# Later plan for the first groups, casts ahead of need, and row buffers by tile

**Profile.** The page is one execution under the profiler, slowest core; times in us unless marked ns, Lnnn a source line. Parts: engine busy times, 40 slices in busy tenths (PEclk is TensorE's granted clock), DMA queues, the critical chain, the costliest instruction groups (busy, mean ns, idle before and its releaser), DMA issues.

```text
span 1710.0 us, 28559 instructions; the slowest of 8 cores (1691.4 to 1710.0 us)
## 1 busy us (share of the span) xinstructions
PE 1505.8 (88%) x8680; PEld 831.0 (49%) x8680; DVE 984.0 (58%) x2066; ACT 634.8 (37%) x1169; POOL 172.9 (10%) x329
## 2 busy tenths in 40 slices
PE   3385999999999998889999969999999988868997
PEld 2253545454545554456565525555454444434554
DVE  2747756546575766756484734867485848262222
ACT  1123443414343434433435333343435343234234
POOL 2301111110000010000001111110002000000000
PEclk9676999999999999989999989999999999878999
DMA  9954499999955425883327999784334533325332
GB/s 177 189 105 179 123 214 223 233 248 205 197 175 192 165 99 167 262 266 127 130 87 185 228 219 231 171 285 168 129 137 147 198 136 108 123 91 195 126 112 86
DMA packets 99516, 292.21 MB, mean 171 GB/s; under 512 B 8614, under 2 KB 39338, under 8 KB 90538
## 3 DMA queue, kind: packets, MB, share of 16 engines
q1 hardware_dynamic: 49242, 191.55, 32.8%
q0 software_dynamic: 36048, 47.45, 20.1%
q10 hardware_dynamic: 14080, 51.39, 9.1%
HBM read 264.87 MB, written 79.76 MB: 202 GB/s over the span
## 4 chain that ended last, share of the span: by engine, by line
PE 65%; DMA 12%; DVE 9%; issue 8%; ACT 4%; POOL 1%; DVEq 0%; SPq 0%; another core or an unknown queue 0%; ACTq 0%; POOLq 0%
PE ps L602 23%; PE ps L587 19%; PE ps L472 8%; PE ps L555 7%; DMA W<-w_ff 5%; DVE acc L1012 4%; DMA Win<-w_in 2%; PE ps L492 2%; DMA x_d<-xF 2%; DVE xs L1050 1%; PE ps L564 1%; DMA W<-w2b 1%; DMA y<-xF 1%; PE ps L465 1%; PE ps L542 1%
## 5 line engine op out<-in xcount | busy, mean ns | idle before, releaser
L602 PE MATMUL ps<-W,ab 128*128 128x512 bf16 x2176 | 509.9, 387 | 24.8 <-DMA W<-w_ff 12.0
L1012 DVE SCALAR_TENSOR_TENSOR acc<-Greg,cA,acc 128x256 f32<-128x256 f32 (+1 forms) x1080 | 447.1, 468 | 3.1 <-DVE CX L936 2.4
L602 PEld LDWEIGHTS ps<-W,ab 128*128 128x128 bf16 x2176 | 212.7, 99 | 282.2 <-issue 55.6
L842 ACT ACTIVATE ab<-ps 128x512 bf16<-128x512 f32 (+1 forms) x320 | 170.3, 533 | 416.5 <-PE ps L587 369.2
L1078 DVE TENSOR_TENSOR xF<-ps,xF 128x512 f32<-128x512 f32 x272 | 185.5, 687 | 205.1 <-PE ps L602 204.7
L587 PE MATMUL ps<-h2B,W 128*128 128x320 bf16 (+1 forms) x1536 | 265.1, 329 | 9.1 <-ACT ab L842 9.1
L472 PE MATMUL ps<-hT,Win 128*128 128x256 bf16 (+1 forms) x2016 | 236.2, 275 | 37.5 <-DMA Win<-w_in 14.0
L587 PE MATMUL ps<-h2A,W 128*128 128x512 bf16 x1024 | 247.6, 394 | 8.7 <-DMA W<-w_ff 6.2
L472 PEld LDWEIGHTS ps<-hT,Win 128*128 128x128 bf16 x2016 | 194.0, 101 | 83.6 <-issue 45.4
L587 PEld LDWEIGHTS ps<-h2B,W 128*128 128x128 bf16 x1536 | 151.3, 99 | 107.4 <-issue 13.8
L830 ACT ACTIVATE ab<-ab 128x512 bf16<-128x512 bf16 (+1 forms) x320 | 176.3, 562 | 0.0
(11 more groups left out here) (127 smaller groups left out, 980.9 us busy)
## 6 DMA issues: line engine op xcount, KB each, us to landing
W<-w1b SPq DMA_DIRECT2D x48, 1024.0 KB, 5.6
W<-w2b SPq DMA_DIRECT2D x96, 512.0 KB, 5.7
x_d<-xB SPq DMA_DIRECT2D x34, 512.0 KB, 3.0
xF<-x_d ACTq DMA_DIRECT2D x34, 512.0 KB, 6.7
W<-w_ff POOLq DMA_DIRECT2D x16, 1024.0 KB, 21.8
W<-w_ff POOLq DMA_DIRECT2D x32, 512.0 KB, 20.0
w1b<-W SPq DMA_DIRECT2D x16, 1024.0 KB, 11.4
w2b<-W SPq DMA_DIRECT2D x32, 512.0 KB, 11.0
```

The source lines that it names most:

```text
L602: ins = h.matmul(ps[b][:], lhsT=ab[:, k, t * 128:(t + 1) * 128], rhs=w2slot(p, q, k)[:, hf * 512:(hf + 1) * 512], start=k == 0, stop=k == 7)
L842: h.activation(out=ab[:, j, o:o + n], in_=ps[unit_bank(key)][:, :n], func=AF.Relu).then_inc(*tick("a_rl", key))
L1012: ins = h.scalar_tensor_tensor(out=acc[:, c, :n], in0=gsrc(gg, c, k), scalar=bcw(l, k, c), in1=acc[:, c, :n], op0=ALU.mult, op1=ALU.add)
```

**Starting point.**

- median of 3 runs: 1718.65 us (1714.06 to 1718.89)
- profiled execution: 1711.62 us
- its span on the slowest core: 1710.0 us (all cores 1691.4 to 1710.0)
- TensorE (PE) busy: 1505.8 us, 88%
- VectorE (DVE) busy: 984.0 us, 58%
- ScalarE (ACT) busy: 634.8 us, 37%
- mean granted clock, slowest core: 0.939
- feed-forward matmuls, L602: 509.9 us
- feed-forward matmuls, L587: 265.1 us and 247.6 us
- long convolution on DVE, L1012: 447.1 us
- longest wait of a decode group's convolution for its history (L1008): 17.8 us
- DMA traffic: 292.21 MB, mean 171 GB/s

**Task.**

```python
for l in range(DEPTH):
    # prompt (xp) and decode tokens (xs) alike:
    z = rmsnorm(x, norm1_g[l]) @ w_in[l]      # 1024 -> 2304, cut into u, v, a, g, b, c, x
    ya = gelu(u) * (tril(W_s) @ layernorm(gelu(v)) + bias)      # 128-position chunks, 8 heads
    xb = concat(hist_b, a * sigmoid(g))       # 30 rows of history; zeros for the prompt
    yb = silu(layernorm(causal_dwconv(xb, b_conv_w) + b_conv_b))  # width 31
    yc = b * causal_dwconv(concat(hist_c, c * x), c_conv_w)     # width 3
    x = x + concat(ya, yb, yc) @ w_out[l]
    x = x + square(relu(rmsnorm(x, norm2_g[l]) @ w_ff1[l])) @ w_ff2[l]  # 1024 -> 4096 -> 1024
y = rmsnorm(x, norm_f_g)
```

**Patch.** The plan's first feed-forward time goes from 132 to 156, the window of group 0 from (0, 80) to (12, 90) and that of group 1 from (50, 80) to (67.5, 90); the preparation steps are moved with them. The load of `Wout`, the first feed-forward casts and the second layer's preparation loads wait for projections of group 0. The last two quarters of layer 1's feed-forward weights are cast from HBM to HBM during layer 0, and piece 4 reloads them. `xs[0]` held the first norm's rows and `xs[1]` the second norm's; now `xs[i]` holds tile i's rows for both norms. The history of the decode group is loaded in two halves, and its convolution goes through one channel block and then the other.

```diff
-CAST = (0, 4)
+def cast(p, q):
+    return p == 0 or (p == 4 and q < 2)
-FT = [132.0]
+FT = [156.0]
-    WINDOW[0] = (0.0, 80.0)
-    WINDOW[1] = (50.0, 80.0)
+    WINDOW[0] = (12.0, 90.0)
+    WINDOW[1] = (67.5, 90.0)
 def due(gg, f):
+    if gg == 1 and f < 0.15:
+        return 36.0 + f / 0.15 * 34.0
...
 pe_prep, act_prep, dve_prep (spatial weights of layer l, then decode preparation)
-                yield 32.0 + 30.0 * l
+                yield 46.0 + 30.0 * l
-                    yield 68.0 + 4 * l + 2 * hg
+                    yield 60.0 + 37 * l + 6 * hg
-                    yield 84.0 + 5 * l + s4
+                    yield 96.0 + 24 * l + 3 * s4
...
 pe_mixer
-                    ins = h.transpose(pb[...], xs[0][:, c * 128:(c + 1) * 128], identb[:])
+                    ins = h.transpose(pb[...], xs[i][:, c * 128:(c + 1) * 128], identb[:])
 (the same in the transposes of the second norm, from xs[1] to xs[i])
...
 load_xA
-                    yield (due(gg, -0.3) if gg > 1 else due(gg, 0.0) - 6.0) + i
+                    yield (due(gg, -0.3) if gg > 1 else 24.0 if gg else -8.0) + i
...
 dve_mixer, first norm (the second norm alike, with e_t2)
-                if i == 1:
-                    h.wait_ge(*at("e_t1", (gg, 0)))
-                elif gg > 0:
-                    h.wait_ge(*at("e_t1", (gg - 1, tiles(gg - 1) - 1)))
-                h.scalar_tensor_tensor(out=xs[0][:], ...)
+                if i in read_by:
+                    h.wait_ge(*at(*read_by[i]))
+                read_by[i] = ("e_t1", (gg, i))
+                h.scalar_tensor_tensor(out=xs[i][:], ...)
...
 long_conv
-                for k in range(31):
-                    for c in range(2):
+                order = [(k, c) for c in range(2) for k in range(31)] if samp else [(k, c) for k in range(31) for c in range(2)]
...
 pool_weights
-            yield 20.0
+            yield 28.0
+            h.wait_ge(*at("e_p", (0, "zg")))
             (the two loads of Wout)
-                            yield 50.0
+                            yield 46.0
+                            h.wait_ge(*at("e_v", (0, 0)))
             (the first feed-forward casts)
...
 pool_cast
+            for q in (2, 3):
+                for b in range(2):
+                    yield FT[2] - 30.0 + 70.0 * (2 * q - 4 + b)
+                    h.dma_start(out=w1b[1, 2 * q + b]..., in_=w_ff1[1, :, c0:c0 + 512]...)
+                    for i in (2 * b, 2 * b + 1):
+                        yield FT[2] - 5.0 + 70.0 * (2 * q - 4 + b) + 25.0 * (i % 2)
+                        h.dma_start(out=w2b[1, 4 * q + i]..., in_=w_ff2[1, r0:r0 + 256, :]...)
...
 sp_prep
-                yield 1.0 + 40 * l
+                yield 1.0 + 49 * l
+                if l == 1:
+                    h.wait_ge(*at("e_v", (0, 0)))
                 (the loads of Wm[l] and of the bias)
-            yield 74.0
+            yield 100.0
-            yield 80.0
+            yield 112.0
-            yield 96.0
+            yield 140.0
...
 sp_mixer, decode group
+                h.wait_ge(*at("v_conv", (gg - 2, 30, 1)))
+                h.wait_ge(*at("a_halo", gg - 1))
+                h.dma_start(out=GS[:, 0, 0:480], in_=gs_d[l][:, 0:480])
                 yield due(gg - 1, 0.70)
                 h.wait_ge(*at("v_conv", (gg - 1, 30, 1)))
                 h.wait_ge(*at("e_st", (l, "gp")))
-                h.dma_start(out=GS[:, :, 0:480], in_=gs_d[l]...)
+                h.dma_start(out=GS[:, 1, 0:480], in_=gs_d[l][:, 480:960])
...
 sp_weights
-                        yield 112.0 if (p, q) == (0, 0) else UNITS[p, q, 1, 4 * b, 0][0]
+                        yield 146.0 if (p, q) == (0, 0) else UNITS[p, q, 1, 4 * b, 0][0]
 sp_reload: reloads are made wherever not cast(p, q); that of piece 4, quarter 2 waits for d_cast
```

More of the change, by code:

```diff
@@ L420, in pe_prep @@
                 ins.then_inc(*tick("e_prep", ("bp", l)))
-            yield 66.0
+            yield 58.0
             h.wait_ge(*at("p_sel", 1))
@@ L432, in pe_prep @@
                     ins.then_inc(*tick("e_prep", ("sel", l, hg)))
+                    yield 63.0 + 37 * l + 6 * hg
                     claim(h, 1, "v_bd", (l, hg))
@@ L464, in pe_mixer @@
                 for c in range(8):
-                    ins = h.transpose(pb[:, c * 128:(c + 1) * 128], xs[0][:, c * 128:(c + 1) * 128], identb[:])
+                    ins = h.transpose(pb[:, c * 128:(c + 1) * 128], xs[i][:, c * 128:(c + 1) * 128], identb[:])
                 ins.then_inc(*tick("e_t1", (gg, i)))
@@ L526, in pe_mixer @@
                     yield due(gg, 0.5 + 0.02 * s)
+                    h.wait_ge(*at("d_gs0", l))
+                    h.wait_ge(*at("d_gs1", l))
                     h.wait_ge(*at("v_glu", gg))
@@ L563, in pe_mixer @@
                 for c in range(8):
-                    ins = h.transpose(pb[:, c * 128:(c + 1) * 128], xs[1][:, c * 128:(c + 1) * 128], identb[:])
+                    ins = h.transpose(pb[:, c * 128:(c + 1) * 128], xs[i][:, c * 128:(c + 1) * 128], identb[:])
                 ins.then_inc(*tick("e_t2", (gg, i)))
@@ L583, in pe_ff @@
                                 h.wait_ge(*at("a_t2", (gg, i)))
-                        h.wait_ge(*at("d_%s1_%d" % ("w" if p in CAST else "v", j // 4), (p, q)))
+                        h.wait_ge(*at("d_%s1_%d" % ("w" if cast(p, q) else "v", j // 4), (p, q)))
                         claim(h, b, "a_rl", key)
@@ L600, in pe_ff @@
                                 u = (p * 4 + q) * 4 + k // 2
-                                h.wait_ge(*at("d_%s2_%d" % ("w" if p in CAST else "v", u % NW2), u))
+                                h.wait_ge(*at("d_%s2_%d" % ("w" if cast(p, q) else "v", u % NW2), u))
                             ins = h.matmul(ps[b][:], lhsT=ab[:, k, t * 128:(t + 1) * 128], rhs=w2slot(p, q, k)[:, hf * 512:(hf + 1) * 512],
@@ L685, in act_prep @@
                 for hg in range(2):
-                    yield 33.0 + 30.0 * l
+                    yield 47.0 + 30.0 * l
                     h.wait_ge(*at("e_prep", ("ws", l, hg)))
@@ L691, in act_prep @@
                 for hg in range(2):
-                    yield 69.0 + 4 * l + 2 * hg
+                    yield 61.0 + 37 * l + 6 * hg
                     h.wait_ge(*at("e_prep", ("sel", l, hg)))
@@ L698, in act_prep @@
                 for s4 in range(4):
-                    yield 85.0 + 5 * l + s4
+                    yield 97.0 + 24 * l + 3 * s4
                     h.wait_ge(*at("e_prep", ("gs", l, s4)))
@@ L854, in act_ff @@
                                  accum_out=st[:, 32 + 4 * t:33 + 4 * t]).then_inc(*tick("a_ssf", (p, t)))
+        read_by = {}
         def dve(h):
+            read_by.clear()
             weave(dve_prep(h), *[dve_mixer(h, gg) for gg in range(NN)], *[dve_ff(h, p) for p in range(NP)])
@@ L871, in dve_prep @@
             for l in range(L):
-                yield 34.5 + 30.0 * l
+                yield 48.5 + 30.0 * l
                 h.wait_ge(*at("e_prep", ("bp", l)))
@@ L876, in dve_prep @@
                 h.tensor_tensor(out=o, in0=ps[2][:], in1=o, op=ALU.add).then_inc(*tick("v_bp", l))
-            yield 67.0
+            yield 59.0
             h.wait_ge(*at("e_prep", "msk"))
@@ L881, in dve_prep @@
                 for hg in range(2):
-                    yield 70.0 + 4 * l + 2 * hg
+                    yield 64.0 + 37 * l + 6 * hg
                     h.wait_ge(*at("e_prep", ("bd", l, hg)))
@@ L897, in dve_mixer @@
                 h.wait_ge(*at("d_g1", l))
-                if i == 1:
-                    h.wait_ge(*at("e_t1", (gg, 0)))
-                elif gg > 0:
-                    h.wait_ge(*at("e_t1", (gg - 1, tiles(gg - 1) - 1)))
-                h.scalar_tensor_tensor(out=xs[0][:], in0=xA[i][:], scalar=st[:, 8 * i + 2:8 * i + 3], in1=g1r[:], op0=ALU.mult,
+                if i in read_by:
+                    h.wait_ge(*at(*read_by[i]))
+                read_by[i] = ("e_t1", (gg, i))
+                h.scalar_tensor_tensor(out=xs[i][:], in0=xA[i][:], scalar=st[:, 8 * i + 2:8 * i + 3], in1=g1r[:], op0=ALU.mult,
                                        op1=ALU.mult).then_inc(*tick("v_xs1", (gg, i)))
@@ new lines, in long_conv @@
+                order = [(k, c) for c in range(2) for k in range(31)] if samp else [(k, c) for k in range(31) for c in range(2)]
+                for no, (k, c) in enumerate(order):
+                    yield due(gg, 0.155 + 0.5 * no / 62)
+                    if k == 0:
+                        if samp:
+                            h.wait_ge(*at("d_gs%d" % c, l))
+                        if c == 0:
+                            h.wait_ge(*at("v_glu", gg))
+                            if g > 0 and not samp:
+                                h.wait_ge(*at("a_halo", gg))
+                            if gg > 0:
+                                h.wait_ge(*at("a_th", gg - 1))
+                                h.wait_ge(*at("v_yb", gg - 1))
```

(66 more changed lines are left out.)

**After the run.** The kernel now needs 1.4% more time.

The changed kernel took 1741.91 us (median of 4 runs, 1739.81 to 1743.72), against 1718.77 us for the kernel before (4 runs). The ratio is 1.0141, with a 95% interval of 1.0119 to 1.0162: some 24 us slower (23 us by the medians).

The account below looks back on a forecast made before the run. TensorE, busy 88% of the span, was taken to bound the kernel; its idle time and lost clock could be won. 10 + 11 + 8 - 3 = 26 us, so 1718.65 falls to 1692 us, range 1664 to 1720.

Parts of the forecast that it names:

- 10 us of gain at the start: First two stretches of rows: of 51 us of TensorE waits, about 10 us back through two row buffers and later plan.
- 11 us in the decode group of layer 1: TensorE's 13.0 us wait for CXS there: loading the history in two halves, the first earlier, gives 11 us back.
- 8 us from fewer casting loads: Layer 1's feed-forward weights, waits of 12.0 and 6.2 us: half the casting loads become plain reloads, about 8 us back.
- 3 us of cost: Subtracted for the added traffic and the convolution going through one channel after the other, each operation depending on the last.
- The way to the other side: At the start, late first feed-forward weights idle TensorE: 30 us lost against gains of 15, 1734 us; slower given 0.13.

**Why the prediction was wrong.**

I forecast 1692 us and the kernel took 1741.91 us. The sum was made of 10 us of gain at the start, 11 us in the decode group of layer 1 and 8 us from fewer casting loads, less 3 us of cost. None of the gains lasted to the end, and the cost was mis-sized by far: the two things that were to cost 3 us together cost some 28 us (the changed kernel stands at a ratio of 1.0141 to the kernel before, and at 0.998 with both put back).

**The main cause is the term that was taken as part of 3 us: the decode convolution going through one channel block and then the other.** Put into the kernel before alone, it costs 19 us (ratio 1.0112). In the changed kernel, putting the alternating order back gave 13 us, and 23 us where the early casts were taken out too. On 128x128 tiles an operation that waits for and reads the result of the one just before it started 0.46 us after it, and one that alternates 0.26 us after. The convolution of a decode group took 34.4 to 34.8 us in place of 24.9 to 25.4, and it isn't hidden: the statistics of the layer norm, on TensorE, wait for the convolution's end, and TensorE's instructions stand in a fixed order behind them. The prediction named the dependence and didn't price it. The trace of the kernel before had the price of the alternating order only, 4.29 us for 16 operations. The Trainium skill, VectorE: DVE Perf Modes, section "The DRAIN you can't avoid", says that eight copies took 13.88 us with a semaphore after each and also with one only after the last, so that the semaphore cost nothing extra there; by that, the order would change nothing here. It did (4 operations in 1.13 us against 1.71 us), and the measurement decides.

**The second cause is the other part of those 3 us: the traffic of the early casts.** Put into the kernel before alone, they cost 17 us (ratio 1.0098). I had reasoned that the DMA engines have room in layer 0. They have it in its middle (busy for 0.49 of 500 to 700 us on core 4 of the kernel before), but not at its end (0.80 of 700 to 780 us), where decode state is stored, the layer's weights are replaced and x is written and read back. There the casts kept SyncE's queue at one small store for 14.32 us and let the load of the next layer's norm weights take 18.7 us instead of 7.6 us, and TensorE waited 13.3 us for normalised rows of layer 1's first group, in place of 1.6 us in all (core 6, and core 4 of the kernel before).

The two causes overlap. Alone they cost 19 and 17 us, together 28 us. With the slower convolution in place, taking the casts out gave 5 us; with the alternating one, 15 us. In the changed kernel the next layer's norm weights landed in 6.7 to 10.2 us over the eight cores and VectorE was idle for 0.9 to 5.5 us before the row that needs them; with the early casts alone they landed in 13.4 to 19.9 us and VectorE was idle for 9.2 to 19.6 us. My reading is that the late convolution had already put off what needs them. That this overlap accounts for the whole difference is argued from the traces and not shown.

**Start, 10 us expected.** The two row buffers and the later plan did what they were to do locally: TensorE's wait for rows fell from 26.8 to 8.3 us. The step that failed is that such a wait, once gone, comes back as time: TensorE then waited longer for the ends of convolutions (10.3 to 18.4 us) and for the weight casts, which start later now. The third group of layer 0 starts 8 us sooner and the fifth no longer does. With convolution order and casts put back, the remaining change came to 0.998 (0.9956 to 1.0004) of the time before.

**Decode group of layer 1, 11 us expected.** The step that failed is "the first half of the history is now loaded before the previous group's convolution ends". SyncE's queue of the changed kernel, core 0 (start, us):

```profile
1500.86 1.69 SPq L1422 DMA_DIRECT2D W<-w2b  x3
1502.65 0.38 SPq L1318 DMA_DIRECT2D g1r<-norm_f_g  x1
...
1505.74 0.76 SPq L1334 DMA_DIRECT2D Greg<-gs_d  x1
1506.66 0.52 SPq L1338 DMA_DIRECT2D Greg<-gs_d  x1
```

The first half was issued at 1505.7 us and the second at 1506.7 us, and VectorE waited 19.4 us for them, before the change 17.2 us on the same core. The load of the final norm's weights (`norm_f_g`) stands ahead of them in the same stream, planned at 0.3 of the last group; the weaving never plans a step sooner than the one ahead of it in its stream, so the history loads were placed behind it, and behind a weight reload that waits for the feed-forward block. Halving the load could not change that. With that one load moved behind them, in the kernel with the order and the casts put back, the time fell by 18 us (ratio 0.9877 to the kernel before, against 0.998). So the wait was worth more than the 11 us I gave it, and the change didn't touch it.

**Casting loads of layer 1, 8 us expected.** Half of the loads did become reloads, but I split the wait in proportion to the loads. The waits of the kernel before, core 4, from 975 to 1075 us and then from 1075 to 1200 us:

```profile
PE ps L602 <- DMA W<-w_ff: 10.4, 4, 3.6
PE ps L587 <- DMA W<-w_ff: 6.2, 2, 4.8
...
PE ps L602 <- DMA W<-w_ff: 1.6, 1, 1.6
```

So 16.6 of the 18.2 us fell in the first two quarters of layer 1's first feed-forward piece, which still cast. The last two quarters had 1.6 us to give. The changed kernel, core 0, waits 21.0 us from 975 to 1075 us and none after it.

**The way to the other side** that I named, late first feed-forward weights with 30 us lost at the start, was not what happened: the waits for casts there grew only from 8.9 to 11.8 us on core 0. The 1734 us named for that case lies nearer the measured time than the forecast by luck, not by its reason.

**What to carry to other kernels.**

Split a wait by the time at which it falls before crediting a change with a share of it: 16.6 of 18.2 us lay in the part that was not changed. Where a chain of short VectorE operations can alternate between two independent accumulators, keep it so, and price a dependent order by its own measurement. In a kernel whose order is fixed by planned times, read the issue time of a transfer in the trace of the kernel before and ask what stands ahead of it in its queue and in its stream; splitting or advancing a load changes nothing if it is held there.

**What the runs showed of the hardware that was not expected.**

A VectorE operation of 128x128 float32 that waits for and reads the last one's result starts 0.46 us after it, an independent one 0.26 us after, though nearly all take 0.34 us by themselves in the trace. And issuing a transfer is not always short: one 96 KB store held SyncE's queue for 14.32 us while casts from HBM to HBM ran beside it. Over the eight cores the longest of that group of three took 8.5 to 14.5 us in the kernel with the early casts alone, and 3.4 to 8.0 us in the kernel before.
